# Expert weights of a mixture-of-experts stage: one rotation over eleven buffers, against two separate rotations with loops

## The edit

Before, chunk `m` of the expert stage goes to slot `m % 11` of one rotation over ring and late buffers, all loads are issued in the order of use, and the first five late buffers are filled once VectorE is through the hybrid mixer's merge (`last_merge`). After, the first three chunks of each pair use the ring alone and the other five the late buffers alone. The late buffers are first filled after `out_product` (`hyb_acc`), behind two more ring chunks. When the first three chunks of a pair have been used, the ring chunks of the pair after the next are requested; when the other five have been used, the late chunks of the next pair. Pairs 2 to 13 are loops on SyncE (two rounds of six) and TensorE, with offsets and semaphore values from a loop register, where they were unrolled. The scatter waits for both halves of its input, where it waited for each half by itself, and it goes by token tile first; the last additions and the output follow that order. The core of the diff:

```diff
-            for n in range(whole, BASE["out"] + RING):
+            for n in range(whole, BASE["out"] + 2 + RING):
                 sp.wait_ge(chunk_used, n + 1 - RING)
                 sp.dma_start(ring[:, n % RING, :], stream[n, :, :]).then_inc(full[n % RING], 16)
-            c = BASE["moe"]
-
-            def expert_chunk(m):
-                at, done, _ = slot_of(m)
-                sp.dma_start(at, source_of(m)).then_inc(done, 16)
-
-            sp.wait_ge(sem("last_merge"), 1)
-            for i in range(LATE):
-                expert_chunk(3 + i)
-            for i in range(3):
-                sp.wait_ge(chunk_used, c - 2 + i)
-                expert_chunk(3 + LATE + i)
-            for m in range(STORE, 8 * NP):
-                sp.wait_ge(chunk_used, c + m - STORE + 1)
-                expert_chunk(m)
+            c, n_ring = BASE["moe"], 8 - LATE
...
+            def pair(r, p, final=False):
+
+                free = c + 8 * (p - 1) + 1
+                for j in range(8):
+                    if j >= n_ring or not final:
+                        sp.wait_ge(chunk_used, r * 48 + (free + j))
+                    if j >= n_ring:
+                        late(r, p, j - n_ring)
+                    elif not final:
+                        in_ring(r, c + n_ring * (p + 1) + j)
+
+            sp.wait_ge(sem("hyb_acc"), 1)
+            for i in range(LATE):
+                late(0, 0, i)
+            sp.wait_ge(chunk_used, c)
+            in_ring(0, c + RING - 1)
+            pair(0, 1)
+            with sp.Fori(0, 2) as r:
+                for p in range(2, 8):
+                    pair(r, p)
+            pair(0, 14)
+            pair(0, 15, final=True)
 
             for b in range(4):
-                h, t = divmod(b, 2)
+                t, h = divmod(b, 2)
...
                 def scatter(r, p, final=False):
 
+                    pe.wait_ge(sem("sp_ys"), r * 12 + 2 * (p + 1))
                     first = isinstance(r, int) and p == 0
-                    for d in range(2):
-                        pe.wait_ge(sem("sp_ys"), r * 12 + (2 * p + d + 1))
-                        for t in range(TT):
+                    for t in range(TT):
+                        for d in range(2):
                             for h in (1, 0):
                                 last = mm(psA[:, 2 * t + d, :], SELT[:, p % 2, t * P:(t + 1) * P],
...
                 pe.wait_ge(sem("rt_gate"), 1)
                 select(0, 0)
-                for p in range(NP):
+                step(0, 0)
+                step(0, 1)
+
+                with pe.Fori(0, 2) as r:
+                    for j in range(6):
+                        step(r, 2 + j)
+                for p in range(14, NP):
                     step(0, p)
                 scatter(0, NP - 1, final=True)
...
-                ve.sem_inc(sem("last_merge"), 1)
                 orders()
```

More of the change, by code:

```diff
@@ L20 @@
 LATE = 5
-STORE = RING + LATE
 EPS = 1e-6
@@ L205, in arrived @@
                 eng.wait_ge(full[n % RING], i * 16 // RING + 16 * (n // RING + 1))
[L207 to L218, removed]
         def take_over(eng, stage):
@@ L296, in _, with late @@
-            sp.wait_ge(sem("last_merge"), 1)
-            for i in range(LATE):
-                expert_chunk(3 + i)
-            for i in range(3):
-                sp.wait_ge(chunk_used, c - 2 + i)
-                expert_chunk(3 + LATE + i)
-            for m in range(STORE, 8 * NP):
-                sp.wait_ge(chunk_used, c + m - STORE + 1)
-                expert_chunk(m)
+            c, n_ring = BASE["moe"], 8 - LATE
+            def late(r, p, i):
+                n = NCHUNK + LATE * p + i
+                src = stream[n, :, :] if isinstance(r, int) else \
+                    stream[bass.ds(r * (6 * LATE) + n, 1), :, :].rearrange("o p n -> (o p) n")
+                sp.dma_start(blk(LATE_AT[i], 3), src).then_inc(sem(f"late_{i}"), 16)
@@ new lines, in in_ring @@
+            def in_ring(r, n):
+                src = stream[n, :, :] if isinstance(r, int) else \
+                    stream[bass.ds(r * (6 * n_ring) + n, 1), :, :].rearrange("o p n -> (o p) n")
+                sp.dma_start(ring[:, n % RING, :], src).then_inc(full[n % RING], 16)
+            def pair(r, p, final=False):
[7 more added lines that the diff above has]
+                        in_ring(r, c + n_ring * (p + 1) + j)
@@ L1370, in gather_half, with half @@
                 last.then_inc(sem("sp_ga"), 1)
+            def half(c, g, a=0, n=512):
+                a += (g % 6) * 512
+                return chunk(c + g // 6, a, a + n)
             def pair_half(r, p, g, a=0, n=512):
+                if g < 48 - 6 * LATE:
+                    return half(BASE["moe"] + (8 - LATE) * p, g, a, n)
                 a += (g % 6) * 512
-                return slot_of(8 * p + g // 6)[0][:, a:a + n]
+                return blk(LATE_AT[(g - 48 + 6 * LATE) // 6], 3)[:, a:a + n]
             def half_arrived(r, p, g):
-                _, done, count = slot_of(8 * p + g // 6)
-                pe.wait_ge(done, count)
+                if g < 48 - 6 * LATE:
+                    arrived(pe, BASE["moe"] + (8 - LATE) * p + g // 6, r * (6 * (8 - LATE)))
+                else:
+                    pe.wait_ge(sem(f"late_{g // 6 - 8 + LATE}"), r * (6 * 16) + 16 * (p + 1))
             def half_used(ins):
@@ L2969, in _ @@
             for b in range(4):
-                h, t = divmod(b, 2)
+                t, h = divmod(b, 2)
                 a = slice(h * 512, (h + 1) * 512)
                 ve.wait_ge(sem("moe_acc"), b + 1)
-                V.tensor_tensor(X[:, t, a], X[:, t, a], psA[:, 2 * t + h, :], ALU.add).then_inc(x_ready, 1)
+                V.tensor_tensor(X[:, t, a], X[:, t, a], psA[:, b, :], ALU.add).then_inc(x_ready, 1)
         @block.gpsimd
```

## The program it belongs to

```python
def second_block(x, ...):
    for l in range(DEPTH_2):                      # one layer
        x = x + hybrid_mixer(rms_norm(x, norm_mix[l]), ...)
        h = rms_norm(x, norm_ffn[l])
        x = x + hier_moe(h, ...)
    return x

def hier_moe(h, w_rg, b_rg, w_re, b_re, w_eg, w_eu, w_ed):
    # router: a group of 8 experts per token, the best two experts in it, two gates
...
    def expert_block(args):
        xb, e = args
        return (jax.nn.silu(xb @ w_eg[e]) * (xb @ w_eu[e])) @ w_ed[e]
...
    return jax.ops.segment_sum(y, tok_s, num_segments=n_tok).reshape(b, s, dm)
```

## The kernel as it stood

| quantity | value |
|---|---|
| time, median of 3 executions | 1849.94 us (1847.76 to 1851.06) |
| time of the profiled execution | 1851.06 us |
| its span in the profile | 1849.3 us |
| TensorE busy | 1780.8 us, 96% |
| VectorE busy | 957.9 us, 52% |
| ScalarE busy | 695.5 us, 38% |
| read from memory | 481.29 MB |
| loads of a chunk into the ring | 244 of 1,536 KB |
| loads of a chunk into the other buffers | 59 of 1,536 KB |

### One profiled run, no edit

One profiled execution on the slowest core, in us unless ns is written; L12 is line 12 of the kernel. 1 busy time (PEld: TensorE's weight loads), 2 busy tenths in 40 slices (PEclk: granted clock), 3 DMA queues, 4 the chain that ended last, 5 costly groups with the idle time before them and its releaser, 6 DMA issues.

```text
span 1849.3 us, 28368 instructions
## 1 busy us (share of the span) xinstructions
PE 1780.8 (96%) x11663; PEld 1392.4 (75%) x11663; DVE 957.9 (52%) x1370; ACT 695.5 (38%) x1067; POOL 21.3 (1%) x14
## 2 busy tenths in 40 slices
PE   7999999999999998999999999999999999999997
PEld 4999988999899996579997899988864544544443
DVE  3988668886784545455455886377631111111111
ACT  4444464444544444444445633456611110110100
POOL 0000000000000000000000111000000000000000
PEclk8999999999999999999999999999999999999999
DMA  9999718997485531254542322443377999999997
GB/s 398 421 367 347 273 69 335 347 343 282 160 341 192 184 125 69 103 197 182 199 173 103 133 108 103 152 162 133 143 312 310 426 425 425 425 426 425 426 424 299
DMA packets 45312, 483.75 MB, mean 262 GB/s; under 512 B 5024, under 2 KB 5152, under 8 KB 6048
## 3 DMA queue, kind: packets, MB, share of 16 engines
q1 hardware_dynamic: 44928, 480.79, 65.8%
q10 hardware_dynamic: 288, 1.57, 0.2%
HBM read 481.29 MB, written 1.05 MB: 261 GB/s over the span
## 4 chain that ended last, share of the span: by engine, by line
PE 80%; DMA 6%; DVE 6%; ACT 4%; issue 2%; DVEq 0%; ACTq 0%
PE psG L465 45%; PE psA L465 20%; PE psS L465 13%; DMA mem<-stream 4%; DMA ring<-stream 2%; ACT H L1613 1%; DVE mem L2557 1%; PE psA L564 1%; DVE X L2262 0%; DVE parts L2202 0%; DVE mem L2247 0%; PE psS L1418 0%; PE psG L863 0%; DVE mem L2131 0%; DVE mem L2806 0%
## 5 line engine op out<-in xcount | busy, mean ns | idle before, releaser
L465 PE MATMUL psG<-parts 128*128 128x256 f32 x6016 | 766.2, 286 | 10.9 <-DVE parts L2202 3.6
L465 PEld LDWEIGHTS psG<-parts 128*128 128x128 f32 x6016 | 744.3, 193 | 35.6 <-issue 18.5
L465 PE MATMUL psA<-parts 128*128 128x512 f32 x1184 | 294.8, 397 | 8.4 <-DVE parts L2367 7.9
L465 PEld LDWEIGHTS psA<-parts 128*128 128x128 f32 x1184 | 216.9, 190 | 67.5 <-issue 25.2
L2140 DVE TENSOR_TENSOR parts<-ring,parts 128x2048 fp32r<-128x2048 f32 x80 | 183.1, 2289 | 110.7 <-ACT parts L1579 110.7
L1579 ACT ACTIVATE parts<-ring 128x2048 fp32r<-128x2048 f32 x80 | 152.9, 1912 | 81.7 <-PE psA L465 81.6
L2131 DVE SCALAR_TENSOR_TENSOR mem<-ring,silc,mem 128x1536 f32<-128x1536 f32 (+1 forms) x98 | 138.9, 1417 | 2.5
L465 PE MATMUL psS<-ring,mem 128*64 128x512 f32 (+1 forms) x580 | 130.5, 593 | 4.4 <-DMA ring<-stream 3.4
L465 PE MATMUL psG<-mem 128*128 128x128 f32 (+4 forms) x848 | 127.5, 380 | 1.8 <-DVE hparts L2834 1.1
L2202 DVE TENSOR_TENSOR parts<-ring,parts 128x1024 fp32r<-128x1024 f32 x76 | 93.4, 1236 | 61.0 <-ACT parts L1599 59.6
L2424 DVE TENSOR_TENSOR mem<-mem,psS 128x512 f32<-128x512 f32 x16 | 11.0, 688 | 217.8 <-ACT mem L2054 217.8
(11 more groups left out here) (381 smaller groups left out, 1513.9 us busy)
## 6 DMA issues: line engine op xcount, KB each, us to landing
ring<-stream SPq DMA_DIRECT2D x244, 1536.0 KB, 8.6
mem<-stream SPq DMA_DIRECT2D x59, 1536.0 KB, 23.9
X<-x_in SPq DMA_DIRECT2D x1, 1024.0 KB, 17.7
ring<-stream SPq DMA_DIRECT2D x1, 1024.0 KB, 22.3
mem<-masks ACTq DMA_DIRECT2D x1, 1024.0 KB, 4.8
x_out<-X SPq DMA_DIRECT2D x4, 256.0 KB, 3.5
ring<-stream SPq DMA_DIRECT2D x1, 512.0 KB, 23.5
mem<-gain_in ACTq DMA_DIRECT2D x1, 512.0 KB, 4.7
```

Source lines behind the costliest of these rows:

```text
L465: return nc.tensor.matmul(out, lhsT, rhs, start=start, stop=stop, skip_group_check=True)
```

## On the chip

The kernel now needs 0.65% more time.

The changed kernel takes 1862.99 us (median of 4, 1861.85 to 1864.12) against 1849.74 us (median of 4) for the kernel before. The ratio is 1.0065, with an interval of 1.0054 to 1.0078: slower by some 12 us at the ratio (the medians lie 13.3 us apart; the median of all 23 executions on record of the changed kernel is 1861.85 us). The profiled execution took 1859.31 us with a span of 1857.5 us; the one before, 1851.06 us with 1849.3 us.

A forecast was written before the change was run, and what follows sets the result against it. The last stage was taken as bound by its weight stream at about 425 GB/s. Late loads (0 to +1 us) and scatter (+0.6 to +1 us) summed to about +1.2 us, giving 1851.2 us, range 1847.5 to 1856.0.

The forecast's parts named there:

- So the end is set by when the stream runs dry: Last stage: TensorE uses up eleven buffered chunks, then waits for transfers, so the weight stream sets the end; 0 to +1 us.
- moves waits to earlier pairs but does not add to the sum: Last stage: late chunks have less lead, which shifts TensorE's waits to earlier pairs without adding to their sum.
- The strongest way to the slower side: Router beside a full stream: fetches or late loads slip 5 us, giving about 1856 us; slower overall got 0.22.
- up to 36 us in a pair: Last stage: once the buffered chunks are used up, TensorE waits for transfers, up to 36 us in a pair.
- The late loads, started later, fit into a stretch in which the stream stood nearly still: Before the expert stage: late loads start at about 1373.3, not 1345, and finish by about 1398; 0 to +1 us.
- TensorE's loop cost hides in about 2 us of slack per pair: Last stage: the cost of TensorE's loop is covered by about 2 us of slack in each pair.
- The new scatter adds 0.6 to 1 us: Final scatter: eight matmuls instead of four after the second half, then four additions instead of three; +0.6 to +1 us.

## Looking back

### Why the prediction was wrong

The cause of the slower time is the order in which chunks are requested. With the two rotations alone put into the kernel before, everything else left as it was, the kernel took 1858.9 us, 8.0 us over the kernel before at the ratio of 1.0043; with the same rotations and the five late chunks of pairs 10 to 14 requested ahead of the next pair's three ring chunks it took 1849.0 us, a ratio of 1.0006 (0.9996 to 1.0017). In the changed kernel itself the same order for pairs 10 to 14 brought the ratio from 1.0065 to 1.0016. So the order accounts for 8 to 9 of the 12 us.

- **"So the end is set by when the stream runs dry": this step failed.** The stream did what was forecast, and ran dry 442 us behind the first expert matmul in both kernels, at 425 GB/s throughout. But the end is the latest, over all pairs, of the last wait plus TensorE's work behind it. A chunk takes 3.7 us of stream. In the order of need the chunk that ends gate and up of the last pair has two chunks behind it in the stream, and 21.0 us of work: 21.0 - 2 x 3.7 = 13.6 us beyond the dry stream. In the changed order, the corresponding chunk of pair 14 has seven behind it, as three chunks of pair 15 went ahead of it, and 48.4 us of work: 48.4 - 7 x 3.7 = 22.5 us beyond. Added to the 442 us these give 455.6 and 464.5 us from the first expert matmul to the end; measured were 455.4 us before, 463.7 us with the rotations alone and 465.3 us in the changed kernel.
- **Less lead for late chunks "moves waits to earlier pairs but does not add to the sum": this was the same mistake.** The waits did move to earlier pairs, and TensorE lost 19.7 us over the pairs where it had lost 9.7 us. Time lost in an early wait is not won back later when TensorE is hardly faster than the stream: a pair takes 27.5 us of work against 29.7 us of stream. Chunks that came too soon lie in buffers while TensorE does the work they can't shorten. The strongest way to the slower side that was named, a slip of the router, did not happen: from the start of the out product to the first expert matmul it is 48.33 us before (1393.94 - 1345.61) and 48.29 us after.
- **The waits "up to 36 us in a pair": a misread row.** The 36.47 us are the time from the request of one chunk to its landing, and TensorE worked through most of it. What it lost to standing still was 9.7 us over all pairs, at most 0.9 us ahead of one matmul. The forecast time doesn't use the 36 us.
- **The late loads, started later, fit into a stretch in which the stream stood nearly still: right as far as the profiles show.** Where the stream had moved 10 and 0 GB/s, it moved 428 and 430. With the order mended for pairs 10 to 14, the changed kernel's last wait ends 435.5 us behind the first expert matmul, against 434.8 us in the mended kernel with the rotations alone and 434.3 us in the kernel before. So the term is 0.7 to 1.2 us at most, against a forecast of 0 to +1 us; it isn't told apart from TensorE's loop, which lies in the same stretch.
- **"TensorE's loop cost hides in about 2 us of slack per pair": borne out in the profile, not settled to the microsecond.** TensorE stood 2.2 us once at the turn of its loop, and the 64 matmuls behind it took 1.9 us longer at a granted clock that fell to 0.50. Both lie ahead of later waits for the stream. Unrolling the loops of SyncE and TensorE in the changed kernel with the order mended for pair 14 took 0.9 us off the profile, and the timed intervals overlap.
- **The new scatter adds 0.6 to 1 us: right in the chain, and given back behind it.** From the last down matmul to the end of the third of the four last additions it took 3.28 us before and 4.20 us after. But from that matmul to the end of the span it is 9.6 us in both. Before, the fourth addition ended at 1843.6 us and the last of the four output transfers started 0.9 us later, as SyncE had spent 1.56 us on the issue of the second one; after, the last transfer started within 0.1 us of the fourth addition (1852.75 us). In all four profiles with the old scatter and output order one issue took 1.4 to 1.6 us, and in all four with the new one the longest took 0.4 to 0.7 us. Why was not shown.

What stays open: with the order mended for pairs 10 to 14, the changed kernel is still at a ratio of 1.0016 (1.0005 to 1.0026), and which of start, TensorE's loop and scatter the 3 us belong to was not told apart. Mending pair 14 alone took 2.1 us off the profile but some 5 us off the ratio, from separate sets of runs; the surplus isn't explained either.

The Trainium skill, on the page "DMA: Bandwidth & Descriptors", section "Where 436 GB/s comes from", puts the ceiling of the on-chip memory's ports at 435 GB/s; by that figure the 425 GB/s of this stream leave, as an estimate, some 2% to win in the rate, and the rate is the same before and after. The page "Perfetto Trace Analysis" of the Trainium skill, section "Optimization Strategy", says that a gap that repeats on the engine that should be saturated can mean too few buffers. Here the chain of the changed kernel has a wait for the stream in pairs 6, 7 and 9 to 14, but the number of buffers is eleven in the slow kernel and in the mended one, so the measurement (1858.9 us and, mended, 1849.0 us with the rotations alone) points to the order of their requests.

### What to carry to other kernels

When a stream bounds a stage, a full queue and an unchanged dry point don't show that the end stays. Look for the last wait in the chain, count what is fetched behind it and what work is left behind it, and ask of every request whether it stands ahead of one that is needed sooner. Splitting one rotation of buffers into two by kind keeps their number but changes the order of requests; if they are to be split, request in the order of need towards the end of the stream. Mending the last such pair only hands the end to the pair before, which won 2.1 us here. Each pair further from the end counts for 29.7 - 27.5 = 2.2 us less, so the 8.9 us between the two orders (22.5 against 13.6 us beyond the dry stream) are used up four pairs ahead of pair 14, at pair 10. With pairs 10 to 14 mended the loss was gone, though the chain still had waits in pairs 6 to 9.

### What the runs showed of the hardware

The stream moved 425 GB/s in the long stretches of both kernels. The router, a chain of small instructions from the end of the out product to the first expert matmul, took 20.59 us beside a stream of 91 GB/s before and 20.55 us beside one of 376 GB/s after. The granted clock of the kernel before was 1.00 (2.4 GHz) from 1394 to 1840 us; in the changed kernel it fell to 0.50 (1.2 GHz) between 1618 and 1620 us, after TensorE had stood still for 2.2 us at the turn of its loop, and was back at 1.00 from 1622 us on. In two other kernels with the same standstill it did not fall. What I had not expected is how closely a count in chunks and pairs gives the time: 8.8 us were worked out for mending pairs 10 to 14, and the stage became 7.9 us shorter with the rotations alone (463.7 to 455.8) and 8.9 us shorter in the changed kernel (465.3 to 456.4).
